# Four local changes of order and buffers in a two-layer hybrid backbone kernel: last quarters, layer entry, MLP entry, final tiles

## The chip, the cores and the metric

The kernel runs on one Trainium2 chip with 8 cores. Each core works on one batch element, and the cores share nothing but the weights that they read. The time is that of the slowest core in device microseconds (us). Engines are named as in the profile: PE is TensorE (matmuls), ACT is ScalarE, DVE is VectorE, POOL is GpSimd and SP is SyncE. PE writes its results to PSUM, which has 8 banks of 128 x 512 f32.

## The reference, cut to what matters

```python
for l in range(DEPTH):                                   # DEPTH = 2
    h_ctx = modulate(rmsnorm(xc, norm1_g[l]), csh1, csc1)
    y_ctx, ctx_states = token_mixers(h_ctx @ w_in[l], *layer_params, zero_states(Bsz))
    h_lat = modulate(rmsnorm(x, norm1_g[l]), sh1, sc1)
    y_lat, _ = token_mixers(h_lat @ w_in[l], *layer_params, ctx_states)
    x = x + g1 * (y_lat @ w_out[l])
    x = x + g2 * sq_relu_mlp(modulate(rmsnorm(x, norm2_g[l]), sh2, sc2), mlp_w1[l], mlp_w2[l])
    if l < DEPTH - 1:
        xc = xc + cg1 * (y_ctx @ w_out[l])
        xc = xc + cg2 * sq_relu_mlp(modulate(rmsnorm(xc, norm2_g[l]), csh2, csc2), mlp_w1[l], mlp_w2[l])
return rmsnorm(x, final_g)
```

There are 2048 latent and 256 context tokens of 1024 features, and the MLP has 4096 hidden features. `token_mixers` holds a gated linear recurrence (RG-LRU), gated linear attention and mLSTM. None of the four changes touches the inside of the mixers, only what stands right before and behind them.

## The kernel before, in words

Every engine's program is written out by hand, in the order in which it runs; semaphores join them. `Sig.up` counts a signal up, `Sig.at` gives what to wait for, and on PE `take(b, signal)` waits until the former reader of PSUM bank b is done and notes the new one.

**A layer** holds the input projections (`lru_in`, `lru_gate_branch`, `low_rank`), the steps of the mixers, and then the MLP part in three passes over tokens (`PASSES`). In layer one a pass has 768 tokens; its parts are 256 and 512 tokens in pass 0, and 384 and 384 in passes 1 and 2. In layer two (latent tokens alone) passes 0 and 1 have two parts of 384, and pass 2 has one part of 512. A pass of the MLP part is:

- the output projection, 8 feature rows x parts, each a chain of 8 matmuls on PE (L571, tile WO), whose result DVE adds to the residual XT (`taken`, L1031);
- the second norm: ACT squares XT into H2 (`squares`), PE sums the squares with a matrix of ones (`sums2`, tile CB), ACT forms the factor RS by Ln and Exp (`factors`), DVE multiplies into one of two tiles TN (`scaled`), and ACT adds the shift into H2 (`shifted`, H<-TN,MOD);
- W1: 32 rows f x parts, a chain of 8 matmuls each (L571, tile RING) in banks 0 to 3; ACT applies ReLU into one of two tiles TM, and DVE squares that into A1Y or A1X (L1023);
- W2: four quarters q, each with two feature rows kt x parts open at once in banks 4 to 7, 32 steps f each (L998); at the end DVE adds the results to XT (L1031, signal `'x'`).

For passes 1 and 2 the output projection and the norm are put behind the quarters of the pass before. For pass 0 nothing stands beside them: PE runs all 16 chains of the projection, both sums, and then W1 row by row.

**Weights** come through a ring of three 1 MB tiles (RING), loaded by POOL's queue when the unit three before has been used (`weights_in`, L1969 for W1 and L1972 for W2).

**After a pass** (`after`): in layer one the squares, sums (`'s1'`, banks 4 and 5), factors and shifts of the next layer's first norm, put into the next pass's W1 rows. For the last pass they stand alone. Then layer two begins: PE has done `lru_in` for chunks 0 to 2 ahead of the sums, and goes on with chunks 3 and 4, which wait for the last shift (`h_ready`), then with the gate branches (bank 5 or 7, emptied by ACT's gelu), the low-rank projection (bank 6) and the second `lru_in`.

In layer two `after` gives the output: per tile of 128 tokens j, PE transposes XT into two banks, DVE copies them into OT (two buffers in turn, L1450), ACT takes the sum of squares (L1914) and Ln and Exp of it, DVE multiplies (L1031, LASTB<-LASTB,SS), and SP sends the tile out (L553). For passes 0 and 1 this lies in the next pass's W1 rows, for pass 2 it stands alone at the end:

```python
                if f % 5 == 2:
                    if p > 0 or j >= 2:
                        e.wait_ge(*d_out[j % 2].at(*((p, j - 2) if j >= 2 else (p - 1, 4 + j))))
                    for half in range(2):
                        e.wait_ge(*pe_fin.at(p, j, half))
                        e.tensor_copy(out=OT[j % 2][:, half * 4:half * 4 + 4, :], ...)
                elif f % 5 == 4:
                    e.wait_ge(*a_fin.at('rs', p, j))
                    stt(OT[j % 2], OT[j % 2], SS[:, 2 + j % 2:3 + j % 2], FG, ALU.mult, ALU.mult)
```

## Time and profile before

| what | value |
|---|---|
| median of 3 runs | 2278.52 us (2276.64 to 2281.74) |
| profiled execution, its own time | 2277.28 us |
| span of its slowest core (core 5) | 2275.7 us |
| spans of the 8 cores | 2263.6 to 2275.7 us |
| mean granted TensorE clock of core 5 | 0.929 |
| busy share of the span: PE, DVE, ACT, POOL | 87%, 49%, 49%, 21% |
| chain that ended last: PE, ACT, DVE, issue, DMA | 74%, 7%, 6%, 6%, 3% |

The span is the time from the first to the last instruction of a core; the execution's own time is 1.6 us more. The granted clock is a share of TensorE's full speed: 1.0 is its upper level of 2.4 GHz, 0.5 its lower level of 1.2 GHz. The chain that ended last is followed back from the last instruction, at each step to what released it. All rows below are of core 5.

### The profile page before, as it was taken

To read this page: it belongs to the slowest core of one execution; us is meant where nothing else is said; L and a number is where in the kernel's file an instruction comes from. 1 tells how busy PE (TensorE), PEld (TensorE's weight loads), DVE (VectorE), ACT (ScalarE), POOL (GpSimd) and SP (SyncE) were. 2 spreads that over 40 slices of the span, in tenths; PEclk is the share of its full clock that TensorE was granted. 3 is DMA by queue.
4 is the path that set the end of the run, shared out by engine and by line. 5 is a ranking of instruction groups with operands and counts; after the bars stand their busy time and mean duration, and the time that the engine had idled before them with its cause. 6 is when DMAs were issued, how large, how long until landed. Compare 5 with 4: busy or idle time off the path is not lost.

```text
span 2275.7 us, 44487 instructions; the slowest of 8 cores (2263.6 to 2275.7 us)
## 1 busy us (share of the span) xinstructions
PE 1985.2 (87%) x15198; PEld 1170.0 (51%) x15198; DVE 1120.4 (49%) x1904; ACT 1107.8 (49%) x2168; POOL 488.6 (21%) x537
## 2 busy tenths in 40 slices
PE   4688999886679999999997889998747999999996
PEld 3345565553346666666653445654424666665543
DVE  5655665676543235234413567667764423532432
ACT  3746678777343035124304678887754312330321
POOL 1122234645401000000101012346460010000010
PEclk9799999997689999999998899999858999999998
DMA  9998887624527657858976112332253756795895
GB/s 200 252 144 92 94 101 121 95 64 122 126 38 100 87 82 146 145 75 151 107 96 110 46 20 20 62 77 56 52 138 88 107 77 84 124 162 75 131 169 90
DMA packets 314233, 234.68 MB, mean 103 GB/s; under 512 B 68704, under 2 KB 288928, under 8 KB 312992
## 3 DMA queue, kind: packets, MB, share of 16 engines
q0 software_dynamic: 263536, 148.34, 51.0%
q1 hardware_dynamic: 41120, 56.23, 8.4%
q10 hardware_dynamic: 9360, 27.26, 3.5%
q8 instruction: 130, 2.13, 0.4%
q14 instruction: 87, 0.71, 0.1%
HBM read 338.19 MB, written 39.06 MB: 166 GB/s over the span
## 4 chain that ended last, share of the span: by engine, by line
PE 74%; ACT 7%; DVE 6%; issue 6%; DMA 3%; POOL 2%; DVEq 0%; ACTq 0%; SPq 0%; POOLq 0%
PE psum L571 46%; PE psum L998 20%; ACT BUF L1491 1%; PE psum L785 1%; DMA ST<-x 1%; DMA RING<-mlp_w 1%; ACT H L1491 1%; PE psum L793 1%; DVE GPL L1034 1%; ACT GRS L1491 1%; POOL LRS L2066 1%; PE psum L765 1%; PE psum L813 1%; DVE TN L1031 1%; ACT LR L1491 1%
## 5 line engine op out<-in xcount | busy, mean ns | idle before, releaser
L571 PE MATMUL psum<-H,RING 128*128 128x384 bf16 (+2 forms) x2816 | 480.4, 333 | 23.3 <-ACT H L1491 21.8
L571 PEld LDWEIGHTS psum<-H,RING 128*128 128x128 bf16 x2816 | 276.6, 98 | 222.2 <-issue 30.9
L998 PE MATMUL psum<-A1Y,RING 128*128 128x384 bf16 (+2 forms) x2112 | 359.4, 331 | 9.1 <-DVE XT L1031 6.2
L1031 DVE SCALAR_TENSOR_TENSOR XT<-psum,MOD,XT 128x384 f32<-128x384 f32 (+2 forms) x176 | 104.3, 626 | 467.7 <-PE psum L998 406.3
L1491 ACT ACTIVATE TM<-psum 128x384 f32<-128x384 f32 (+2 forms) x352 | 175.5, 500 | 295.4 <-PE psum L571 151.5
L998 PEld LDWEIGHTS psum<-A1Y,RING 128*128 128x128 bf16 x2112 | 206.1, 98 | 160.1 <-issue 15.4
L1023 DVE TENSOR_TENSOR A1Y<-TM 128x384 bf16<-128x384 f32 (+2 forms) x264 | 149.5, 570 | 188.4 <-ACT TM L1491 188.1
L1023 DVE TENSOR_TENSOR GSC<-psum,CB 128x1024 bf16<-128x1024 f32 x108 | 131.7, 1220 | 84.5 <-PE psum L765 64.8
L1491 ACT ACTIVATE H<-XT 128x384 bf16<-128x384 f32 (+2 forms) x88 | 42.5, 525 | 266.7 <-DVE XT L1031 266.7
L1972 POOL DMA_DIRECT2D RING<-mlp_w x48 | 54.8, 1141 | 504.2 <-PE psum L998 341.0
L1969 POOL DMA_DIRECT2D RING<-mlp_w x48 | 42.2, 878 | 462.4 <-PE psum L571 339.6
L571 PE MATMUL psum<-BUF,WO 128*128 128x384 bf16 (+2 forms) x704 | 123.8, 339 | 8.1 <-DVE BUF L1031 8.1
L998 PE MATMUL psum<-A1X,RING 128*128 128x384 bf16 (+2 forms) x704 | 121.7, 331 | 0.0
L2044 POOL TENSOR_TENSOR BUF<-GZ,GRS 128x512 bf16<-128x512 f32 (+1 forms) x60 | 76.1, 1269 | 178.8 <-ACT GRS L1491 151.5
L1031 DVE SCALAR_TENSOR_TENSOR TN<-XT,A,RS 128x384 f32<-128x384 f32 (+2 forms) x136 | 80.4, 623 | 43.0 <-ACT RS L1491 21.3
L571 PEld LDWEIGHTS psum<-BUF,WO 128*128 128x128 bf16 x704 | 70.2, 100 | 60.4 <-issue 13.3
L998 PEld LDWEIGHTS psum<-A1X,RING 128*128 128x128 bf16 x704 | 68.9, 98 | 48.9
L1034 DVE TENSOR_TENSOR_SCAN GPL<-RST,GPL 128x512 f32<-128x512 bf16 (+1 forms) x60 | 66.1, 1143 | 46.4 <-ACT GPL L1491 46.4
L1023 DVE TENSOR_TENSOR A1X<-TM 128x384 bf16<-128x384 f32 (+2 forms) x88 | 49.6, 570 | 55.7 <-ACT TM L1491 55.4
L2037 POOL TENSOR_TENSOR MH<-MT 128x256 f32<-128x256 f32 x54 | 49.6, 918 | 105.6 <-DVE MT L1023 100.6
L1491 ACT ACTIVATE BUF<-psum 128x512 bf16<-128x512 f32 (+1 forms) x80 | 43.0, 554 | 59.7 <-PE psum L571 59.3
L1234 DVE TENSOR_TENSOR_SCAN GS<-GU,GDF 128x1152 bf16<-128x1152 f32 (+1 forms) x24 | 63.8, 2697 | 12.1 <-ACT GU L1491 12.1
(226 smaller groups left out, 3266.4 us busy)
## 6 DMA issues: line engine op xcount, KB each, us to landing
RING<-mlp_w POOLq DMA_DIRECT2D x96, 1024.0 KB, 9.5
AH<-ada_w POOLq DMA_DIRECT2D x40, 512.0 KB, 10.5
XT<-xs ACTq DMA_DIRECT2D x5, 3072.0 KB, 15.7
xs<-XL SPq DMA_DIRECT2D x8, 1152.0 KB, 20.9
xs<-XT ACTq DMA_DIRECT2D x3, 3072.0 KB, 19.3
ST<-x SPq DMA_DIRECT2D x16, 512.0 KB, 7.5
LXS<-xc SPq DMA_DIRECT2D x32, 256.0 KB, 3.3
out<-LASTB SPq DMA_DIRECT2D x16, 512.0 KB, 7.0
```

What stands on the lines that cost most here:

```text
L571: inst = e.matmul(out, lhsT=lhsT, rhs=rhs, start=(i == 0), stop=(i == len(pairs) - 1))
L765: inst = e.matmul(ps((3 + h) * 512 + (j * 2 + d) * 128, 128), lhsT=GKD[gi % 2][d][hs, tok], rhs=GQD[gi % 2][d][hs, tok], start=True, stop= ...
L998: inst = e.matmul(ps(b * 512, n), lhsT=v3(RING[i % NR], 256)[:, f % 16, kt * 128:(kt + 1) * 128], rhs=a1t(l, f, t0 - p0, n), start=(f == 0 ...
L1023: return e.tensor_tensor(out=out, in0=in0, in1=in1, op=op)
L1031: return e.scalar_tensor_tensor(out=out, in0=in0, scalar=sc, in1=in1, op0=op0, op1=op1)
L1034: return e.tensor_tensor_scan(out=out, data0=d0, data1=d1, initial=init, op0=ALU.mult, op1=ALU.add)
L1234: e.tensor_tensor_scan(out=GS[gi % 2][d][:, 0:m * NCH], data0=GU[d][:, 0:m * NCH], data1=GDF[d][:, 0:m * NCH], initial=0.0, op0=ALU.add, o ...
L1491: return e.activation(out=out, in_=in_, func=func, **kw)
L1969: e.dma_start(out=v3(RING[i], 512), in_=cols(w1_d[l], u * 512, 512)).then_inc(*d_ring[i].landed(l, p, u))
L1972: e.dma_start(out=v3(RING[i], 256), in_=wm2_d[l][h * 2048:(h + 1) * 2048, q * 256:(q + 1) * 256].rearrange('(f p) c -> p f c', p=128)).the ...
L2037: e.tensor_tensor(out=MH[n % 2][:, 2 * p:2 * p + 2].rearrange('p t h f -> p h t f'), in0=t[:, :, :, 0, :], in1=t[:, :, :, 1, :], op=ALU.ad ...
L2044: e.tensor_tensor(out=Y[:, gi + 2, t0:t0 + w], in0=GZ[n % 2][:, 0:w], in1=GRS[:, 0:w], op=ALU.mult).then_inc(*g_at.up('y', l, n))
```

## The change

Four things, and the diff cut to them. In the diff the new lines of ACT and DVE mirror those of PE.

- **Odd last quarters.** `product_bank` gives the quarters q = 1 and 3 of each layer's last pass banks 0 to 3 and not 4 to 7.
- **Layer two's start.** Of the input projections of layer two, two gate branches and one low-rank projection stand ahead of `lru_in` for chunks 3 and 4; and `h_ready` of chunk 3 now waits for the first part of pass 2 alone.
- **First MLP pass by parts.** In pass 0 of both layers PE projects all of part 0, half of part 1, sums part 0, and projects the rest; W1 begins with rows 0 to 7 of part 0 alone, with the sums of part 1 behind the first of them; DVE and ACT put the norm of part 1 between the first rows of W1.
- **Last tiles.** OT has four buffers; in pass 2 of layer two DVE copies tile j + 1 before it scales tile j, and the transposes of the four tiles go to eight banks (`turn_bank`).

```diff
+def product_bank(l, p, q, kt, s):
+    low = p == len(PASSES[l]) - 1 and q % 2 == 1
+    return (0 if low else 4) + kt * 2 + s
...
-    OT = [LASTB[:, :, 128:256], LASTB[:, :, 256:384]]
+    OT = [LASTB[:, :, 128 + 128 * i:256 + 128 * i] for i in range(4)]
...
-        p = [0, 0, 1, 2, 2][c]
-        return a_mlp.at('h1', l - 1, p, 1, 7)
+        p, s = [(0, 1), (0, 1), (1, 1), (2, 0), (2, 1)][c]
+        return a_mlp.at('h1', l - 1, p, s, 7)
+    def w1_order(p, ns):
+        if p > 0:
+            return [(f, s) for f in range(32) for s in range(ns)]
+        return [(f, s) for s in range(ns) for f in range(8)] + [(f, s) for f in range(8, 32) for s in range(ns)]
+    def op_bank(p, k, s, ns):
+        return (s * 8 + k if p == 0 else k * ns + s) % 4
+    def sums_bank(p, s):
+        return s + 4 if p == 0 else s
+    def turn_bank(p, j, half):
+        return (4 + j * 2 + half) % 8 if p == 2 else 4 + j % 2 * 2 + half
...
-            for c in range(5 if l == 0 else 2):
-                lru_in(0, 3 * l + c)
+            if l == 0:
+                for c in range(5):
+                    lru_in(0, c)
             lru_gate_branch(0, 0)
             lru_gate_branch(0, 1)
             low_rank(0)
+            if l > 0:
+                lru_in(0, 3)
+                lru_in(0, 4)
             lru_gate_branch(0, 2)
...
-            out_proj(0, range(8))
-            sums2(0)
+            out_proj(0, range(8), [0])
+            out_proj(0, range(4), [1])
+            sums2(0, [0])
+            out_proj(0, range(4, 8), [1])
             for p, (p0, pn, subs) in enumerate(passes):
                 ns = len(subs)
-                for f in range(32):
+                for x, (f, s) in enumerate(w1_order(p, ns)):
...
+                    if p == 0 and x == 1:
+                        sums2(0, [1])
+                    for t0, n, _ in subs[s:s + 1]:
+                        b = x % 4
                         take(b, a_mlp, 'rl', l, p, f, s)
...
-                                b = 4 + kt * 2 + s
+                                b = product_bank(l, p, q, kt, s)
                                 if f == 0:
                                     take(b, v_mlp, 'x', l, p, 2 * q + kt, s)
...
-            taken(0, range(8))
-            norm2(0)
+            taken(0, range(8), [0])
+            taken(0, range(4), [1])
+            for k in range(8):
+                scaled('2', 0, 0, k, A2[:, l])
+                if k < 4:
+                    taken(0, [4 + k], [1])
...
+                    if p == 0 and 1 <= x < 5:
+                        scaled('2', 0, 1, 2 * x - 2, A2[:, l])
+                        scaled('2', 0, 1, 2 * x - 1, A2[:, l])
...
-            for f in range(32):
-                after(len(passes) - 1, f)
+            if l < DEPTH - 1:
+                for f in range(32):
+                    after(len(passes) - 1, f)
+            else:
+                last_copies(2, 0)
+                for j in range(4):
+                    if j < 3:
+                        last_copies(2, j + 1)
+                    last_scaled(2, j)
...
+                    if p == 0 and i == 0:
+                        factors('2', 0, 1)
+                    if p == 0 and 1 <= i < 5:
+                        shifted('2', 0, 1, 2 * i - 2)
+                        shifted('2', 0, 1, 2 * i - 1)
```

How the instructions move is shown at three places. On **PE at the start of layer two** (Wx is `lru_in`, Wga the gate branch, Wl the low-rank projection, CB the sums of squares), before:

```order
L571 MATMUL psum<-BUF_65,Wx_89 128x512 x16
L571 MATMUL psum<-BUF_65,CB 128x384 x16
L571 MATMUL psum<-BUF_65,Wx_89 128x512 x16
L571 MATMUL psum<-BUF_65,Wga_91 128x256 x8
L571 MATMUL psum<-BUF_65,Wga_91 128x512 x8
L571 MATMUL psum<-BUF_65,Wl 16x256 x8
L571 MATMUL psum<-BUF_65,Wga_91 128x512 x8
```

and with the change:

```order
L593 MATMUL psum<-BUF_65,Wx_89 128x512 x16
L593 MATMUL psum<-BUF_65,CB 128x384 x16
L593 MATMUL psum<-BUF_65,Wga_91 128x256 x8
L593 MATMUL psum<-BUF_65,Wga_91 128x512 x8
L593 MATMUL psum<-BUF_65,Wl 16x256 x8
L593 MATMUL psum<-BUF_65,Wx_89 128x512 x16
L593 MATMUL psum<-BUF_65,Wga_91 128x512 x8
```

The three chains on Wga and Wl have passed the 16 matmuls of `lru_in` for chunks 3 and 4. On **DVE at the entry to layer one's MLP part**, with the change (XT0 is the residual, TN0 and TN1 the scaled rows of the norm, A1Y the squared ReLU of W1):

```order
L1066 SCALAR_TENSOR_TENSOR XT0_74<-psum,MOD_48,XT0_74 128x256 x8
L1066 SCALAR_TENSOR_TENSOR XT0_74<-psum,MOD_48,XT0_74 128x512 x4
L1066 SCALAR_TENSOR_TENSOR TN0_80<-XT0_74,A2_50,RS_85 128x256
L1066 SCALAR_TENSOR_TENSOR XT0_74<-psum,MOD_48,XT0_74 128x512
L1066 SCALAR_TENSOR_TENSOR TN1_81<-XT0_74,A2_50,RS_85 128x256
...
L1058 TENSOR_TENSOR A1Y0_86<-TM0_78 128x256
L1058 TENSOR_TENSOR A1Y0_86<-TM1_79 128x256
L1066 SCALAR_TENSOR_TENSOR TN0_80<-XT0_74,A2_50,RS_85 128x512
L1066 SCALAR_TENSOR_TENSOR TN1_81<-XT0_74,A2_50,RS_85 128x512
L1058 TENSOR_TENSOR A1Y0_86<-TM0_78 128x256
```

Before, the 16 rows into XT0 alternated between 256 and 512 columns, and the 16 rows into TN0 and TN1 stood behind them all and ahead of every A1Y; now those of 512 columns stand in pairs behind the A1Y rows of W1's chains 1 to 4. On **DVE at the end of the program**, before:

```order
L1450 COPY LASTB_88<-psum 128x4x128 x2
L1031 SCALAR_TENSOR_TENSOR LASTB_88<-LASTB_88,SS_55 128x8x128
L1450 COPY LASTB_88<-psum 128x4x128 x2
L1031 SCALAR_TENSOR_TENSOR LASTB_88<-LASTB_88,SS_55 128x8x128
L1450 COPY LASTB_88<-psum 128x4x128 x2
```

and with the change:

```order
L1494 COPY LASTB_88<-psum 128x4x128 x4
L1066 SCALAR_TENSOR_TENSOR LASTB_88<-LASTB_88,SS_55 128x8x128
L1494 COPY LASTB_88<-psum 128x4x128 x2
L1066 SCALAR_TENSOR_TENSOR LASTB_88<-LASTB_88,SS_55 128x8x128
L1494 COPY LASTB_88<-psum 128x4x128 x2
L1066 SCALAR_TENSOR_TENSOR LASTB_88<-LASTB_88,SS_55 128x8x128 x2
```

The copies of a tile now stand ahead of the scaling of the tile before it.

## Rows read from the trace of the kernel before

**Rows 1.** Chain of waits, layer one's last pass: start us, us, what and how many.

```profile
1119.22 20.81 PE psum L998 x128
1141.98 20.49 PE psum L998 x125
1164.41 20.49 PE psum L998 x125
```

**Rows 2.** Timeline of PE, layer two's last pass: start, us, what, in brackets idle before.

```profile
2206.86 10.30 PE L998 MATMUL psum<-A1Y,RING 128*128 128x512 bf16 x47 [0.28 <-DVE XT L1031]
2217.00 3.62 PE L998 MATMUL psum<-A1X,RING 128*128 128x512 bf16 x16
2222.06 10.30 PE L998 MATMUL psum<-A1Y,RING 128*128 128x512 bf16 x47 [0.28 <-DVE XT L1031]
```

**Rows 3.** Timeline of POOL, one load of the ring in that pass.

```profile
2206.27 1.14 POOL L1972 DMA_DIRECT2D RING<-mlp_w  x1 [7.94 <-PE psum L998]
```

**Rows 4.** DMA issues, loads issued at 2179, 2206 and 2229 us: size, us to landing.

```profile
RING<-mlp_w POOLq DMA_DIRECT2D x1, 1024.0 KB, 18.6
...
RING<-mlp_w POOLq DMA_DIRECT2D x1, 1024.0 KB, 11.8
...
RING<-mlp_w POOLq DMA_DIRECT2D x1, 1024.0 KB, 9.2
```

**Rows 5.** Timeline of PE, start of layer two.

```profile
1232.77 5.84 PE L571 MATMUL psum<-BUF,Wx 128*128 128x512 bf16 x16 [13.07 <-ACT BUF L1491]
...
1242.11 1.90 PE L571 MATMUL psum<-BUF,Wga 128*128 128x512 bf16 x8
```

**Rows 6.** Timeline of ACT, start of layer two: last read of the sums, first gelu.

```profile
1219.79 0.58 ACT L1491 ACTIVATE RS<-psum,EPSC 128x384 f32<-128x384 f32 x1 [1.31 <-PE psum L571]
...
1240.86 1.05 ACT L1491 ACTIVATE BUF<-psum 128x256 bf16<-128x256 f32 x2
```

**Rows 7.** Timeline of PE, entry to the MLP part of both layers.

```profile
607.90 23.29 PE L571 MATMUL psum<-BUF,WO 128*128 128x256 bf16 x128 [4.07 <-DVE BUF L1031]
...
650.30 5.04 PE L571 MATMUL psum<-H,RING 128*128 128x512 bf16 x19 [5.35 <-ACT H L1491]
...
1748.58 3.64 PE L571 MATMUL psum<-H,RING 128*128 128x384 bf16 x13 [3.28 <-ACT H L1491]
```

**Rows 8.** Timeline of DVE, the norm at layer one's entry.

```profile
641.45 0.88 DVE L1031 SCALAR_TENSOR_TENSOR TN<-XT,A,RS 128x256 f32<-128x256 f32 x2 [0.37 <-ACT H L1491]
642.71 1.42 DVE L1031 SCALAR_TENSOR_TENSOR TN<-XT,A,RS 128x512 f32<-128x512 f32 x2 [0.37 <-ACT H L1491]
644.45 1.42 DVE L1031 SCALAR_TENSOR_TENSOR TN<-XT,A,RS 128x512 f32<-128x512 f32 x2 [0.33 <-ACT H L1491]
...
650.53 0.43 DVE L1023 TENSOR_TENSOR A1Y<-TM 128x256 bf16<-128x256 f32 x1 [1.19 <-ACT TM L1491]
```

**Rows 9.** Timeline of ACT at the same place: factor, shifts, first ReLU.

```profile
636.96 0.69 ACT L1491 ACTIVATE RS<-psum,EPSC 128x512 f32<-128x512 f32 x1 [1.37 <-PE psum L571]
...
645.29 1.39 ACT L1491 ACTIVATE H<-TN,MOD 128x512 bf16<-128x512 f32 x2 [0.35 <-DVE TN L1031]
```

**Rows 10.** Stretches: window, its us, busy us of PE, PEld, DVE, ACT, POOL; granted clock; DMA.

```profile
632.00:651.00 19.00, 4.52 (x19) 2.02 (x19) 9.67 (x18) 14.14 (x27) 0.00 (x0) 0.71 0.00 1
...
548.00:607.00 59.00, 28.49 (x211) 14.47 (x211) 39.20 (x65) 34.92 (x59) 37.60 (x36) 0.50 0.62 142
...
2206.00:2252.00 46.00, 42.40 (x192) 18.53 (x192) 4.61 (x8) 0.00 (x0) 4.57 (x4) 1.00 0.84 101
```

**Rows 11.** Timeline of DVE, the last four tiles.

```profile
2253.31 1.29 DVE L1450 COPY LASTB<-psum 128x512 f32<-128x512 f32 x2 [0.99 <-PE psum L963]
2256.74 1.28 DVE L1031 SCALAR_TENSOR_TENSOR LASTB<-LASTB,SS 128x1024 f32<-128x1024 f32 x1 [2.14 <-ACT SS L1491]
...
2270.60 1.28 DVE L1031 SCALAR_TENSOR_TENSOR LASTB<-LASTB,SS 128x1024 f32<-128x1024 f32 x1 [2.14 <-ACT SS L1491]
```

**Rows 12.** Timeline of ACT, the first of them: sum of squares.

```profile
2254.80 1.03 ACT L1914 ACTIVATE psum<-LASTB 128x1024 f32<-128x1024 f32 x1 [65.68 <-DVE LASTB L1450]
```

More of the change, by code:

```diff
@@ L421, in program @@
     d_wo = sig('d_wo'); d_ring = [sig('d_ring%d' % i) for i in range(NR)]
-    d_out = [sig('d_out%d' % i) for i in range(2)]
+    d_out = [sig('d_out%d' % i) for i in range(4)]
     pe_x = sig('pe_x'); pe_ada = sig('pe_ada'); pe_norm = sig('pe_norm'); pe_lr = sig('pe_lr')
@@ L935, in out_proj, with sums2 @@
                     for s, (t0, n, _) in enumerate(subs):
-                        b = (k * len(subs) + s) % 4
+                        if s not in parts:
+                            continue
+                        b = op_bank(p, k, s, len(subs))
                         take(b, v_mlp, 'xo', l, p, k, s)
                         chain(ps(b * 512, n), [(WO[:, g, k * 128:(k + 1) * 128], Y[:, g, t0:t0 + n]) for g in range(8)]).then_inc(*pe_mlp.up('op', l, p, k, s))
-            def sums2(p):
+            def sums2(p, parts=(0, 1)):
                 for s, (t0, n, _) in enumerate(passes[p][2]):
+                    if s not in parts:
+                        continue
                     o = t0 - passes[p][0]
+                    b = sums_bank(p, s)
                     e.wait_ge(*a_mlp.at('sq2', l, p, s))
-                    take(s, a_mlp, 'ln2', l, p, s)
-                    chain(ps(s * 512, n), [(ONESb, H2[k][:, o:o + n]) for k in range(8)]).then_inc(*pe_mlp.up('s2', l, p, s))
+                    take(b, a_mlp, 'ln2', l, p, s)
+                    chain(ps(b * 512, n), [(ONESb, H2[k][:, o:o + n]) for k in range(8)]).then_inc(*pe_mlp.up('s2', l, p, s))
             def after(p, f):
@@ L1410, in vector_program, with taken @@
             passes = PASSES[l]
-            def taken(p, ks):
+            def taken(p, ks, parts=(0, 1)):
                 subs = passes[p][2]
@@ L1415, in taken @@
                     for s, (t0, n, s_) in enumerate(subs):
+                        if s not in parts:
+                            continue
                         x = XT[p % 2][:, k, t0 - passes[p][0]:t0 - passes[p][0] + n]
@@ L1445, in after @@
                 if f % 5 == 2:
-                    if p > 0 or j >= 2:
-                        e.wait_ge(*d_out[j % 2].at(*((p, j - 2) if j >= 2 else (p - 1, 4 + j))))
-                    for half in range(2):
-                        e.wait_ge(*pe_fin.at(p, j, half))
-                        e.tensor_copy(out=OT[j % 2][:, half * 4:half * 4 + 4, :], in_=v3(ps((4 + j % 2 * 2 + half) * 512, 512), 128)).then_inc(*v_fin.up('c', p, j, half))
-                elif f % 5 == 4:
-                    if p == 0 and j == 0:
-                        e.wait_ge(*d_fg.at())
-                    e.wait_ge(*a_fin.at('rs', p, j))
-                    stt(OT[j % 2], OT[j % 2], SS[:, 2 + j % 2:3 + j % 2], FG, ALU.mult, ALU.mult).then_inc(*v_fin.up('y', p, j))
@@ L1457, in vector_program, with last_copies @@
-            taken(0, range(8))
-            norm2(0)
+                    last_copies(p, j)
+                elif f % 5 == 4:
+                    last_scaled(p, j)
+            def last_copies(p, j):
+                if j >= 4:
+                    e.wait_ge(*d_out[j % 4].at(p, j - 4))
+                elif p > 0:
+                    e.wait_ge(*d_out[j].at(p - 1, j + 4 if j < 2 else j))
+                for half in range(2):
+                    e.wait_ge(*pe_fin.at(p, j, half))
+                    e.tensor_copy(out=OT[j % 4][:, half * 4:half * 4 + 4, :], in_=v3(ps(turn_bank(p, j, half) * 512, 512), 128)).then_inc(*v_fin.up('c', p, j, half))
@@ L1922, in scalar_program @@
             tokens(1)
-            norm2a(0)
-            norm2b(0)
+            squares('2', 0, 0, range(8))
+            squares('2', 0, 1, range(2))
+            factors('2', 0, 0)
+            for k in range(8):
+                shifted('2', 0, 0, k)
+                if k < 6:
+                    squares('2', 0, 1, [2 + k])
             for p, (p0, pn, subs) in enumerate(passes):
                 ns = len(subs)
-                for f in range(32):
-                    for s, (t0, n, _) in enumerate(subs):
-                        i = f * ns + s
+                order = w1_order(p, ns)
+                for i, (f, s) in enumerate(order):
+                    for t0, n, _ in subs[s:s + 1]:
                         e.wait_ge(*pe_mlp.at('w1', l, p, f, s))
                         if i >= 2:
-                            e.wait_ge(*v_mlp.at('a', l, p, (i - 2) // ns, (i - 2) % ns))
+                            e.wait_ge(*v_mlp.at('a', l, p, *order[i - 2]))
                         elif p > 0:
```

45 lines of the change are left out of this document (24 added, 21 removed).

## Prediction

> **What bounds the kernel now.** I read the table of the profile first: PE is busy for 87% of the span and is 74% of the chain that ended last, so a change pays only where PE stands still, or behind PE's end. Then I looked in the timeline of PE for such pauses and found five places that the change touches.
>
> Between the quarters of layer one's last pass PE starts 22.43 us apart, though a quarter's 128 matmuls take 20.81 [rows 1]: PE waits there until DVE has emptied the banks. In layer two's last pass the distance is 15.20 us [rows 2], and 64 matmuls at the 0.2157 us that 47 of them show (2217.00 less 2206.86) are 13.80. At the start of layer two PE rests 13.07 us for ACT's shifts [rows 5], with gate branches and low-rank projections behind it in its program that need none of what it waits for. At the entry to the MLP part 42.4 us pass from the first matmul of the projection (607.90) to the first W1 chain of part 1 (650.30) [rows 7], and in the last 19 of them PE is busy for 4.52 [rows 10]. At the end of the program four tiles go through PE, DVE, ACT and DVE one after the other, (2270.60 - 2256.74) / 3 = 4.62 us for each [rows 11].
>
> PE's chains of eight matmuls are priced from the same rows: 20.81 / 128 is 0.163 us for 384 columns, so a chain is 1.30; 0.2157 for 512 gives 1.73, and half of that, 0.87, is taken for 256.
>
> **Odd last quarters.** Nothing is added. Quarters 1 and 3 take banks 0 to 3, whose last readers are ReLUs that ended a quarter before; quarter 2 finds banks 4 to 7 empty for a whole quarter. Three waits go in each layer: 3 x (22.43 - 20.81) = 4.9 us and 3 x (15.20 - 13.80) = 4.2 us, all on the path, together **9.1 us**. In layer one the next layer's `lru_in` now finds its banks 0 to 2 used by quarter 3. It waits some tenths for DVE, ahead of a longer wait for ACT's squares, and so costs nothing. In layer two the next thing to be late is the ring. The load issued at 2206.27 lands 11.8 us later [rows 3, 4], at 2218.1. Without the pauses PE asks for it at 2205.3 + 2 x 6.9 = 2219.1 (2205.3 is the end of the unit whose slot it takes), and it has 1.0 us to spare. Bounds for the layer two part: 0, if the loads come 4 us later, and 4.2.
>
> **Layer two's start.** Three chains (0.87 + 1.73 + 0.87 = 3.5 us) go into the rest of 13.07. Their bank is free when ACT has read the second sum, at 1219.79 + 0.58 = 1220.4 [rows 6], and even at twice the price they end by 1227.4. `lru_in` for chunk 3 follows in the rest too. For chunk 4 PE still starts at 1232.77, now with 8 matmuls and not 16. What is late next is ACT: its first gelu stands behind the reads of all five chunks, and the third gate branch needs the bank that this gelu empties. Before, the gelu started 2.3 us after the end of `lru_in` (1240.86 less 1238.6) [rows 5, 6]. Now `lru_in` ends at 1232.77 + 3.5 (at the low clock) = 1236.2, the gelu starts at 1238.5, and the third gate branch at some 1239.0; before it was 1242.11. That is 3.1 us. The rest of 2.8 us ahead of it may leave PE's clock low: after the rest of 13.07 the first 16 matmuls took 365 ns each and not 216 [rows 5], 2.4 us in all. I take off half of that: **2.0 us**. The bounds are 0 (all of the gain goes into the clock) and 5.2 (no wait for the gelu: three chains and chunk 3).
>
> **First MLP pass by parts.** No instruction is added or taken away; five kinds change their order on three engines. By hand for layer one: the projection's 23.29 us [rows 7] and the sum of part 0 in its midst (0.87) end at 632.1. DVE's last row into XT takes 0.75 (from a pair's 1.42 [rows 8]). Behind it stand the last four rows of part 0's norm, two pairs of 1.26 (642.71 less 641.45 [rows 8]), among which ACT squares two rows of part 1, 0.5 each: 636.5. The first W1 chain and the sum of part 1 follow, 0.87 + 1.73: 639.2. Ln and Exp of 0.69 and 0.63 [rows 9] with their hand-overs, 1.6: 640.8. Then come four rounds, in each of which DVE's square (0.43), its first TN (0.75), ACT's two shifts (1.39) and ACT's next ReLU (some 0.4) follow one another, since each stands behind the other in a program or in a buffer: with hand-overs 3.1 us, where a pair alone had 1.74 (644.45 less 642.71) [rows 8, 9]. That makes 653.3, and part 1's first W1 chain starts at 653.5, 3.2 us later than the 650.30 of before. But by then seven more chains of part 0 are done, 7 x 0.87 = 6.1 us: a gain of 2.9. For layer two, with 384 columns in both parts, the same steps give 1753.1 against 1748.58, and 7 x 1.30 = 9.1 us done: a gain of 4.6. PE waits in short pieces there, and in the 19 us of before its mean granted clock was 0.71 [rows 10]; seven chains at the low level would take 18.2 us in layer two, where their cover is 13.8. I take off 2.0 for that: **5.5 us**. The bounds are -2 (all chains at the low level) and 11 (rounds hardly dearer than a pair). On the ring: tile 0 is given back after 12 chains and its next content is needed 12 chains later, some 17 us in layer one, against the 9.2 to 11.8 us of a load [rows 4].
>
> **Last tiles.** DVE's scaling of tile 0 stays at 2256.74; the copies of tile 1 lie in DVE's wait of 2.14 [rows 11]. From there DVE has one scaling and one pair of copies for each tile, 2.4 us, and ACT's block of four steps takes 1.94 with its hand-overs (2254.80 to DVE's 2256.74) [rows 11, 12], so DVE sets the pace. Scalings start at 2259.1 and 2261.5; for the last one ACT's block starts behind the last copies at 2261.7, and it starts at 2263.7, not at 2270.60. Four output transfers follow each other by 2.4 us, not 4.6, for which I take off 0.1: **6.8 us**. The bounds are 4.5 (3.1 us for each tile) and 7. For the output of passes 0 and 1 the third and fourth buffer take waits from DVE that PE did not feel; costed at nothing, and if they come back PE still has its banks.
>
> **Sum**: 9.1 + 2.0 + 5.5 + 6.8 = 23.4 us off the profiled execution's own 2277.28 is 2253.9, so **2254**. The median of the runs is 1.2 us above that execution, less than the sum is good for.
>
> **The rivals.**
> - *The rounds eat the gain at the MLP entry* (with the clock at its low level for all of the 14 chains, 0 is left of 5.5): 2259.5. For it speaks that the rounds are my own construction, with no row that shows them. Chance 0.15.
> - *The rounds are cheap*: DVE and ACT overlap more than in my chain of steps, and 11 us come, 2248. Chance 0.10.
> - *The ring becomes the bound in layer two's last pass.* The load issued at 2179 took 18.6 us where the last one took 9.2 [rows 4]; output tiles of pass 1 go out beside the former. If four buffers send them closer together, loads come later and the 4.2 us are lost: 2258. Against it: from 2206 on no output is left, and the margin is 1.0 us. Chance 0.08. The Trainium skill (DMA: Bandwidth & Descriptors, "Issuing engines are not separate DMA queues") speaks for this one: transfers started by SyncE and by GpSimd run on the same 16 engines and interleave. By that rule the sum would be 19.2 us, this rival's.
> - *Slower.* PE keeps its low clock after the MLP entry, since part 0's chains come in short bursts. Every us at 0.5 costs half a us, so 23.4 + 4.6 of loss need 56 us more at that level than before, 28 in each layer: from there the change is slower, and at 35 in each it gives 2277.3 + 11.6 = 2289. For it: in the 59 us ahead of the first MLP entry the clock stays at 0.50 while PE is busy for 28.49 [rows 10]. Against it: behind the entry W1 has full banks, and in the last pass of layer two, where each quarter begins with two short waits, the clock stays at 1.00 for 46 us [rows 10]. Chance 0.02. The Trainium skill (TensorE: Matmul & The Clock Gate, "A second HAM failure mode: psum-queue depth-cycling") states the rule behind it: short idle spells at the hand-over of PSUM banks make the clock swing between its two levels. With that rule the trace does not agree in the last pass; by it this rival's 2289 would be the sum.
> - *The change does not do what it says*: another wait holds PE at each of the places, and nothing comes, 2276. Chance 0.02.
>
> **How the numbers follow.** The forecast has 0.63, with a range of its own from 2250 to 2259. To 2247 and 2263 the other cases on the fast side come in, and 0.15 is left out on both sides. A measurement can tell some 0.2% or 4.6 us from no change. Faster by more than that has 0.96, within it 0.02, slower 0.02.
>
> **What would show it.** In the profile after, quarters of the last passes should start 20.8 and 13.8 us apart. PE should run three chains on Wga and Wl at about 1221, relative to the old times, and the third gate branch some 2 to 3 us earlier, counted from the end of the last quarter. W1's first chain on part 1 should start 45.6 us after the projection's first matmul in both layers, with eight chains of part 0 done. The last scalings should start 2.4 us apart, and the end be 12 us behind the first of them. I am wrong if the rounds last much more or less than 3.1 us, if loads of the ring show up as releasers in the last quarters, or if the granted clock stays at 0.5 behind the entries.

## The result, and the profile after

The changed kernel is faster: the ratio of its time to that of the kernel before is 0.9899, with a 95% interval of 0.9877 to 0.9921. At 2278.52 us that is 2255.5 us, 23 us less. The profiled execution took 2257.67 us, with a span of 2256.1 us on its slowest core (core 2) and a mean granted clock of 0.936 there, where core 5 had 0.929 before. Executions in which the cores of one die ran at a lower clock than the others are left out of all ratios; of the changed kernel's six, two are left.

The spans of single cores scatter by tens of us, also in stages that no edit touches. So I cut every trace into the same stages, by the start of the matmul that opens each, and took the mean over the 8 cores. The column "again" is another profiled execution of the unchanged kernel before.

| stage, mean of 8 cores, us | before | again | after | change |
|---|---|---|---|---|
| start to the projection of layer one | 599.89 | 603.37 | 604.99 | +5.10 |
| projection to first W2, layer one | 127.30 | 127.20 | 123.99 | -3.31 |
| on to the last pass's W2 | 384.80 | 384.80 | 384.80 | 0 |
| last pass's W2, layer one | 87.93 | 87.93 | 83.04 | -4.89 |
| on to the third gate branch of layer two | 36.03 | 35.90 | 31.28 | -4.75 |
| on to the mixers' first matmul | 34.81 | 34.81 | 36.49 | +1.68 |
| mixers of layer two | 430.46 | 430.37 | 431.04 | +0.58 |
| projection to first W2, layer two | 124.86 | 125.05 | 120.77 | -4.09 |
| on to the last pass's W2 | 356.45 | 357.62 | 357.79 | +1.34 |
| last pass's W2, layer two | 61.34 | 60.92 | 58.02 | -3.32 |
| last W2 matmul to the end | 25.11 | 25.11 | 18.27 | -6.84 |

The stages that the change touches give 4.89 + 4.75 - 1.68 + 3.31 + 4.09 + 3.32 + 6.84 = 25.5 us. The others add 7.0 us, so in these two profiles the mean span falls by 18.5. The repetition of the kernel before shows 3.5 and 1.2 us more in two of the same places without any change, so most of the 7.0 is taken for chance.

Now the lines that answer to those of before. The timeline of PE in the last pass of layer one (start us, us, what):

```profile
1121.10 15.76 PE L1033 MATMUL psum<-A1Y,RING 128*128 128x384 bf16 x96
1136.70 5.36 PE L1033 MATMUL psum<-A1X,RING 128*128 128x384 bf16 x32
1141.90 15.76 PE L1033 MATMUL psum<-A1Y,RING 128*128 128x384 bf16 x96
...
1162.70 15.76 PE L1033 MATMUL psum<-A1Y,RING 128*128 128x384 bf16 x96
```

The quarters start 20.80 us apart where it was 22.43 [rows 1], and no row has a wait in brackets. In this layer PE now stands at no quarter's start. The start of layer two on the same engine:

```profile
1204.85 4.49 PE L593 MATMUL psum<-BUF,Wx 128*128 128x256 bf16 x24 [0.38 <-DVE XT L1066]
1212.74 2.76 PE L593 MATMUL psum<-BUF,CB 128*128 128x384 bf16 x16 [3.41 <-ACT BUF L1550]
1216.32 2.76 PE L593 MATMUL psum<-BUF,Wga 128*128 128x256 bf16 x16 [0.82 <-ACT RS L1550]
1219.01 1.04 PE L593 MATMUL psum<-BUF,Wl 128*16 128x256 bf16 x8
1222.58 1.89 PE L593 MATMUL psum<-BUF,Wx 128*128 128x512 bf16 x8 [2.52 <-DVE TN L1066]
1228.58 3.46 PE L593 MATMUL psum<-BUF,Wx 128*128 128x512 bf16 x8 [4.11 <-ACT BUF L1550]
1234.75 3.16 PE L593 MATMUL psum<-BUF,Wga 128*128 128x512 bf16 x8 [2.72 <-ACT BUF L1550]
```

The rest of 13.07 us [rows 5] has become 0.82, 2.52 and 4.11 us, with the three chains and `lru_in` for chunk 3 between them, and a rest of 2.72 us is new behind chunk 4. But chunk 4's eight matmuls take 3.46 us where chunk 3's took 1.89: they run at the lower clock, and so does the third gate branch. What PE waits for in the last of these rests stands in ACT's timeline:

```profile
1232.13 0.78 ACT L1550 ACTIVATE XC<-psum,PRM 128x512 f32<-128x512 f32 x1 [0.87 <-PE psum L593]
1232.93 1.28 ACT L1550 ACT_TABLE_LOAD   x1
1234.22 0.87 ACT L1550 ACTIVATE BUF<-psum 128x256 bf16<-128x256 f32 x2
```

The gelu stands behind the read of chunk 4 and behind a table load of 1.28 us. The Trainium skill (ScalarE: Activation LUTs, "What ACT_TABLE_LOAD costs") has about 1283 ns for such a load, whatever the table, and the trace agrees with 1.28 us. It adds a drain of about 1380 ns for a switch between tables; the trace does not agree with that here, since the read ends at 1232.91 and the gelu starts at 1234.22. In the kernel before, this load stood there too, ahead of its gelu, and is part of the 2.3 us that I had counted from the end of `lru_in` to the gelu.

The entry to layer one's MLP part, on PE and then on DVE:

```profile
611.92 16.71 PE L593 MATMUL psum<-BUF,WO 128*128 128x256 bf16 x96 [4.07 <-DVE BUF L1066]
...
640.64 1.28 PE L593 MATMUL psum<-H,RING 128*128 128x256 bf16 x8 [4.24 <-ACT H L1550]
641.72 3.36 PE L593 MATMUL psum<-H,CB 128*128 128x512 bf16 x8
644.92 4.53 PE L593 MATMUL psum<-H,RING 128*128 128x256 bf16 x40
649.94 1.03 PE L593 MATMUL psum<-H,RING 128*128 128x256 bf16 x8 [0.49 <-ACT TM L1550]
652.88 1.03 PE L593 MATMUL psum<-H,RING 128*128 128x256 bf16 x8 [1.91 <-ACT TM L1550]
658.49 21.86 PE L593 MATMUL psum<-H,RING 128*128 128x512 bf16 x105 [4.57 <-ACT H L1550]
```

```profile
647.31 1.41 DVE L1066 SCALAR_TENSOR_TENSOR TN<-XT,A,RS 128x512 f32<-128x512 f32 x2
649.90 0.43 DVE L1058 TENSOR_TENSOR A1Y<-TM 128x256 bf16<-128x256 f32 x1 [1.19 <-ACT TM L1550]
650.24 1.41 DVE L1066 SCALAR_TENSOR_TENSOR TN<-XT,A,RS 128x512 f32<-128x512 f32 x2
```

The rounds last 650.24 - 647.31 = 2.93 us, in which DVE rests 1.19 for the next ReLU. Part 1's first W1 chain starts 658.49 - 611.92 = 46.6 us after the projection's first matmul (45.8 in the mean over cores; 46.4 in layer two), and eight chains of part 0 are behind it. The sum of part 1 took 3.36 us, the longest of the eight cores (2.4 to 2.8 on the others); at the upper level such a chain takes 1.89, as a run below shows. The granted clock of these stretches (window, its us, busy us of PE, PEld, DVE, ACT, POOL; clock; DMA share and GB/s) shows the same:

```profile
641.00:645.00 4.00, 4.00 (x16) 1.76 (x14) 0.43 (x1) 0.38 (x1) 0.00 (x0) 0.57 0.00 0
645.00:650.00 5.00, 4.51 (x42) 3.81 (x41) 1.85 (x4) 3.24 (x6) 0.00 (x0) 1.00 0.00 2
650.00:655.00 5.00, 2.01 (x16) 1.33 (x16) 3.40 (x6) 2.63 (x5) 0.00 (x0) 0.99 0.01 3
655.00:659.00 4.00, 0.51 (x2) 0.27 (x3) 2.04 (x4) 2.60 (x6) 0.00 (x0) 0.50 0.00 0
659.00:662.00 3.00, 3.00 (x9) 1.03 (x8) 0.90 (x3) 0.38 (x1) 0.00 (x0) 0.54 0.00 0
662.00:665.00 3.00, 3.00 (x15) 1.37 (x14) 1.14 (x2) 1.19 (x2) 0.00 (x0) 1.00 0.00 0
```

The clock is low in two stretches. One follows the rest of 4.24 us ahead of W1's first chain, the other begins in the rest of 4.57 us ahead of part 1's; in the first rounds, from 645 to 655, it is at 0.99 to 1.00. The kernel before has a low stretch in the same place, behind its rest of 5.35 us ahead of part 1's first chain [rows 7] (core 5):

```profile
650.00:655.00 5.00, 4.70 (x19) 2.18 (x20) 0.81 (x2) 1.18 (x4) 0.00 (x0) 0.64 0.02 3
655.00:660.00 5.00, 5.00 (x33) 3.05 (x32) 1.95 (x5) 1.81 (x4) 0.00 (x0) 1.00 0.00 0
```

Last, DVE in the final tiles:

```profile
2240.56 2.48 DVE L1494 COPY LASTB<-psum 128x512 f32<-128x512 f32 x4 [0.99 <-PE psum L994]
2243.98 1.28 DVE L1066 SCALAR_TENSOR_TENSOR LASTB<-LASTB,SS 128x1024 f32<-128x1024 f32 x1 [0.94 <-ACT SS L1550]
2245.18 1.28 DVE L1494 COPY LASTB<-psum 128x512 f32<-128x512 f32 x2
2246.38 1.27 DVE L1066 SCALAR_TENSOR_TENSOR LASTB<-LASTB,SS 128x1024 f32<-128x1024 f32 x1
2247.58 1.28 DVE L1494 COPY LASTB<-psum 128x512 f32<-128x512 f32 x2
2248.77 1.27 DVE L1066 SCALAR_TENSOR_TENSOR LASTB<-LASTB,SS 128x1024 f32<-128x1024 f32 x1
2250.99 1.28 DVE L1066 SCALAR_TENSOR_TENSOR LASTB<-LASTB,SS 128x1024 f32<-128x1024 f32 x1 [0.94 <-ACT SS L1550]
```

The first three scalings are 2.40 us apart with no rest between them, and the fourth follows 2.22 behind, where they were 4.62 apart with one of 2.14 each [rows 11], and the end comes 12.1 us behind the start of the first.

### The profile page after: what moved, and what is told of

Its sections match the earlier page's. It is cut to its first block, busy times and chain, and to the rows that moved or that the text cites. A ratio compares the mean times of both kernels' runs of the same rounds, so it can differ in the third digit from the quotient of the medians.

```text
span 2256.1 us, 44490 instructions; the slowest of 8 cores (2236.6 to 2256.1 us)
## 1 busy us (share of the span) xinstructions
PE 1981.9 (88%) x15198; PEld 1170.7 (52%) x15198; DVE 1123.0 (50%) x1904; ACT 1107.3 (49%) x2168; POOL 487.8 (22%) x537
## 4 chain that ended last, share of the span: by engine, by line
PE 71%; ACT 8%; issue 7%; DVE 7%; DMA 5%; POOL 2%; DVEq 0%; ACTq 0%; POOLq 0%; SPq 0%
PE psum L593 44%; PE psum L1033 20%; ACT BUF L1550 1%; DMA AH<-ada_w 1%; DMA RING<-mlp_w 1%; PE psum L811 1%; DMA ST<-x 1%; ACT LR L1550 1%; ACT LE L1550 1%; DMA LHB<-hf 1%; ACT GRS L1550 1%; PE psum L819 1%; DVE GPL L1069 1%; POOL LRS L2135 1%; DVE LE L1069 1%
## 5 line engine op out<-in xcount | busy, mean ns | idle before, releaser
L593 PEld LDWEIGHTS psum<-BUF,WO 128*128 128x128 bf16 x704 | 71.0, 101 | 60.4 <-issue 12.1
L1269 DVE TENSOR_TENSOR_SCAN GS<-GU,GDF 128x1152 bf16<-128x1152 f32 (+1 forms) x24 | 63.8, 2699 | 12.1 <-ACT GU L1550 12.1
```

The source lines that it names most:

```text
L593: inst = e.matmul(out, lhsT=lhsT, rhs=rhs, start=(i == 0), stop=(i == len(pairs) - 1))
L1269: e.tensor_tensor_scan(out=GS[gi % 2][d][:, 0:m * NCH], data0=GU[d][:, 0:m * NCH], data1=GDF[d][:, 0:m * NCH], initial=0.0, op0=ALU.add, o ...
```

## The experiments

My theory was the sum of the prediction, with one thing in doubt from the first look: whether the clock had cost what I took off for it. The rivals were that one part hides the loss of another, and that the ring takes back what the last quarters give. Each run was timed beside the kernel before on its own chip, where that took 2282 to 2285 us, and each ratio is to that; the stages of each run come from one profiled execution.

**The kernel before, once more.** It shows how far the unchanged stages scatter.

> The kernel before once more, for a second profile. If the 5.1 us by which the first stage (up to the projection of layer one) was longer in the profile after than before is chance, this profile's mean over the cores lies somewhere between the two (599.9 and 605.0 us) or beside them, with unchanged code. If it is the change's doing by a way I do not see, this profile shows 599.9 within 1 us.

It took 2281.71 us. The stages are in the table above: those that the change touches agree within 0.5 us, and the start of the program is 3.5 us longer. So the stages can tell parts apart that the whole time can't.

**The quarters alone**, in the kernel before:

```diff
-                                b = 4 + kt * 2 + s
+                                b = product_bank(l, p, q, kt, s)
```

> Before plus product_bank alone. My theory: 4.9 us less in layer one's last pass (83.04 for 87.93 in the mean over the cores between the first and last W2 matmul), and in layer two's last pass 4.2 less in W2 if loads of the ring keep up, or 3.3 as in the changed kernel if a load of the ring takes the place of the waits. If the ring loses time because the four output buffers send tiles closer together, the 4.2 come here in full, since the buffers are the two of before. Total 2270.

The ratio is 0.9953 (0.9935 to 0.9972), 10.7 us. The last passes got 4.87 and 3.57 us shorter. What I had not foreseen is a further gain of 1.43 us behind layer one's last quarter. In the mean over the cores half of it lies in the sums of squares, 8 + 8 matmuls on CB, which took 5.00 us in the kernel before and take 4.28 here, and half in what follows, above all in the 16 matmuls of `lru_in` for chunks 3 and 4. On core 5 the former took 4.11 and take 4.13, and the latter took 5.84 and take 4.92. No instruction of theirs is changed. The matmuls are the same and only their durations differ, so I read this as the clock's: the work behind the last quarter is shifted in time, and more of it falls where the clock is high.

**Layer two's start alone**, in the kernel before: the order of PE's projections and `h_ready`, as in the diff of the change.

> Before plus the new order at the start of layer two alone. My theory: the third gate branch 4.8 us earlier behind the last quarter and the mixers' first matmul 3.1 us earlier, as in the changed kernel, since this place has no part in the other three changes; the difference of 1.7 us is TensorE's low clock behind the rests. The rival, that quarters in other banks or a shorter rest play into it, wants less than 2 or more than 4 us. Total 2275.

The ratio is 0.9989 (0.9974 to 1.0005), not told from 1 by the whole time. The stages show it: 4.12 us less to the third gate branch, 1.59 more behind it, 2.53 in all, where I had expected 4.8 and 3.1. The 1.59 are the clock again: third gate branch and low-rank projection took 3.57 and 2.97 us on core 2, and 1.90 and 1.89 before.

**The MLP entry taken out** of the changed kernel:

```diff
-        return [(f, s) for s in range(ns) for f in range(8)] + [(f, s) for f in range(8, 32) for s in range(ns)]
+        return [(f, s) for f in range(32) for s in range(ns)]
...
-            out_proj(0, range(8), [0])
-            out_proj(0, range(4), [1])
-            sums2(0, [0])
-            out_proj(0, range(4, 8), [1])
+            out_proj(0, range(8))
+            sums2(0)
```

and the same on ACT and DVE.

> The changed kernel with the old order at the MLP entry. My theory: the stretch from the projection's first matmul to the first W2 matmul of pass 0 goes back from 124.0 and 120.8 us to 127.3 and 124.9 (means over the cores), and the total rises by 7.4 us to about 2263. The rival, that the entry's gain is given back in the passes behind it, wants a rise of less than 4.

The ratio is 0.9926 (0.9898 to 0.9955). The entries took 126.57 and 124.52 us where the changed kernel has 123.99 and 120.77, so this part is worth 2.6 and 3.7 us, 6.3 and not the expected 7.4; the kernel before, without the other three parts, took 0.7 and 0.3 us more than this run in the same stages. The other stages kept their gains but for 0.8 us at layer two's start, and nothing was given back in the passes behind.

**The last tiles taken out** of the changed kernel (two buffers, old order, old banks for the transposes):

```diff
-    OT = [LASTB[:, :, 128 + 128 * i:256 + 128 * i] for i in range(4)]
+    OT = [LASTB[:, :, 128:256], LASTB[:, :, 256:384]]
...
-                last_copies(2, 0)
                 for j in range(4):
-                    if j < 3:
-                        last_copies(2, j + 1)
+                    last_copies(2, j)
                     last_scaled(2, j)
```

> The changed kernel with two output buffers, the old banks for the transposes and copy and scaling of a tile in turn. My theory: the end, from the last W2 matmul on, goes back from 18.3 to 25.1 us, and nothing else moves by more than its spread; the output buffers of passes 0 and 1 are worth nothing. The rival, that two more buffers disturb or help the ring, wants layer two's W2 of the last pass to leave 57.0 to 58.5 us (mean over the cores).

The ratio is 0.9921 (0.9901 to 0.9940). The end went back to 25.12 us, and layer two's last pass took 58.33 against 58.02. So four buffers neither help nor disturb the ring there by more than its spread. DVE's timeline has the old shape:

```profile
2246.34 1.29 DVE L1066 SCALAR_TENSOR_TENSOR LASTB<-LASTB,SS 128x1024 f32<-128x1024 f32 x1 [2.13 <-ACT SS L1546]
2247.55 1.28 DVE L1492 COPY LASTB<-psum 128x512 f32<-128x512 f32 x2
2250.96 1.29 DVE L1066 SCALAR_TENSOR_TENSOR LASTB<-LASTB,SS 128x1024 f32<-128x1024 f32 x1 [2.13 <-ACT SS L1546]
```

**Two rounds of four rows** where the change has four of two, on DVE and likewise on ACT:

```diff
-                    if p == 0 and 1 <= x < 5:
-                        scaled('2', 0, 1, 2 * x - 2, A2[:, l])
-                        scaled('2', 0, 1, 2 * x - 1, A2[:, l])
+                    if p == 0 and x in (1, 3):
+                        for k in range(2 * x - 2, 2 * x + 2):
+                            scaled('2', 0, 1, k, A2[:, l])
```

> The changed kernel with the norm of part 1 in two rounds of four rows (behind W1's chains 1 and 3) and not in four of two. If a round is dear because DVE's square, first TN, ACT's shifts and the next ReLU stand in one chain, then two rounds of four rows cost 2 x (2.9 + 1.7) = 9.3 us in layer one for 4 x 2.94 = 11.8 before, and the stretch from the projection to W2 gets shorter by some 2 us in each layer (122 and 119). If the entry waits for something else (the clock, the sums of part 1), it stays at 124.0 and 120.8.

2253.42 us, ratio 0.9864 (0.9847 to 0.9881). The entries took 121.80 and 118.56 us, 2.2 less in each. DVE shows why:

```profile
643.60 1.41 DVE L1066 SCALAR_TENSOR_TENSOR TN<-XT,A,RS 128x512 f32<-128x512 f32 x2
645.33 1.41 DVE L1066 SCALAR_TENSOR_TENSOR TN<-XT,A,RS 128x512 f32<-128x512 f32 x2 [0.32 <-ACT H L1550]
647.93 0.76 DVE L1058 TENSOR_TENSOR A1Y<-TM 128x256 bf16<-128x256 f32 x2 [1.19 <-ACT TM L1550]
648.61 1.41 DVE L1066 SCALAR_TENSOR_TENSOR TN<-XT,A,RS 128x512 f32<-128x512 f32 x2
```

A round of four rows takes 648.61 - 643.60 = 5.01 us, two rounds of two took 5.87. The turn from ACT's ReLU to DVE (1.19) is paid once for four rows. That makes 1.7 of the 2.2 us; in the mean over the cores part 1's first chain starts 1.8 and 1.7 us earlier in the two layers, and the other 0.4 and 0.5 lie behind it.

**Gelus ahead of the last chunk's read** on ACT, in both layers; it is meant for layer two's start:

```diff
-            for c in range(5):
+            for c in range(4):
                 conv_middle(0, c)
             gelu(0, 0)
             gelu(0, 1)
+            conv_middle(0, 4)
```

> The changed kernel with ACT's first two gelus ahead of its read of chunk 4 in both layers. In the changed kernel the third gate branch waits for the first gelu, which stands behind the read of chunk 4 and a table load of 1.28 us. If that is the wait, the third gate branch follows lru_in for chunk 4 at once, and it starts some 2.5 us earlier in layer two: 28.8 for 31.3 us behind the last quarter, and the total is 2 us lower. If the clock is what counts there, the chains that then start sooner run at its low level and the mixers begin no earlier (67.8 us behind the last quarter, as now).

2259.5 us, ratio 0.9895 (0.9878 to 0.9913). The start of layer two got 0.99 + 1.45 = 2.44 us shorter. The whole time doesn't show it: the interval is 4 us to either side, and unchanged stages were 3 us longer in this profile. The third gate branch came 0.99 us earlier and not 2.5 as expected. Half a us of the difference lies in the sums of squares, which took 4.06 us in this profile and 3.55 in the changed kernel's, with no edit there. For the rest, on core 2 a rest of 1.17 us is left of 2.72, since the table load still stands ahead of the gelu. The gate branch behind it runs at the upper level:

```profile
1224.08 3.36 PE L593 MATMUL psum<-BUF,Wx 128*128 128x512 bf16 x8 [4.11 <-ACT BUF L1550]
1228.61 1.89 PE L593 MATMUL psum<-BUF,Wga 128*128 128x512 bf16 x8 [1.17 <-ACT BUF L1550]
```

**PE kept busy at layer two's start**: the first low-rank chain computed nine times, in PE's rests; the last one, behind chunk 4, is the one used, where the changed kernel has its only one ahead of chunk 3.

```diff
+                again(3)
                 lru_in(0, 3)
+                again(3)
                 lru_in(0, 4)
+                again(2)
                 low_rank(0)
```

> The changed kernel with the first low-rank chain computed nine times over, three times ahead of lru_in for chunk 3, three ahead of that for chunk 4 and three behind it (the last one counts), so that PE has work in its rests. If 1.7 us of the start's gain are lost to the low clock, the granted clock stays at 1.0 there, lru_in for chunk 4 takes 1.9 and not 3.5 us, and the mixers begin 2 to 3 us earlier than the 67.8 behind the last quarter. If the clock has no part in it, the extra chains gain nothing or cost what they delay DVE, 0 to 2 us.

2255.98 us, ratio 0.9878 (0.9861 to 0.9896); the start of layer two got 0.26 + 1.69 = 1.95 us shorter. The matmuls of `lru_in` for chunks 3 and 4 and of the third gate branch, on every core that has a full record, run at the upper level:

```profile
1218.30 2.79 PE L593 MATMUL psum<-BUF,Wl 128*16 128x256 bf16 x24
1222.48 1.89 PE L593 MATMUL psum<-BUF,Wx 128*128 128x512 bf16 x8 [1.40 <-ACT BUF L1560]
```

So of the changed kernel's time at this place, 2 us were the clock's, or 2.5 if counted from the end of the sums of squares, which stand ahead of the added chains and took half a us more here.

**PE kept busy at the MLP entries**: eleven chains on constants in an unused bank, their results never read, three ahead of W1's first chain and then

```diff
+                    if p == 0 and 6 <= x <= 8:
+                        filler([1, 2, 4][x - 6])
```

> The changed kernel with eleven chains of eight matmuls (256 columns, constants, an unused bank, result never read) put into PE's waits at both MLP entries: three ahead of the first W1 chain, one and two ahead of the seventh and eighth, and four ahead of part 1's first. What is computed stays the same. Theory 'the clock costs at the entries': in the changed kernel the sum of part 1 took 3.36 us where 512 columns take 1.73, and the first W1 chains of part 1 about 1.7 us more than at the upper level, so with PE kept busy 2.5 to 3.3 us go in layer one's stage from the projection to W2 (123.99 to about 121) and about as much in layer two's (120.77 to about 118). Rival 'DVE and ACT set the pace, the low clock lies in their cover': nothing goes, or the added chains cost up to 1 us in each layer.

The ratio is 0.9879 (0.9855 to 0.9902). The entries took 120.26 us (3.73 less) and 119.46 (1.31 less). In layer one the sum of part 1 took 1.89 us and not 3.36:

```profile
635.65 1.03 PE L593 MATMUL psum<-H,RING 128*128 128x256 bf16 x8 [1.61 <-ACT H L1558]
636.52 1.89 PE L593 MATMUL psum<-H,CB 128*128 128x512 bf16 x8
```

The clock costs at the entries, and mostly in layer one, where 121 was expected; the rival, that DVE and ACT cover it, is out there. In layer two 118 was expected, and the part ahead of part 1's first chain did not get shorter (46.66 us against 46.44), only what follows.

**Two rounds and gelus ahead together**, both edits as above.

> The changed kernel with two rounds of four norm rows at the MLP entries and the gelus ahead of the last chunk's read at layer two's start, without any added matmul. Both gains are at different places, so they should add up: stage from the projection to W2 121.8 and 118.6 us (2.2 less each), last W2 of layer one to layer two's first mixer chain 65.3 (2.4 less). In all some 6.8 us off the changed kernel, about 2248.5, ratio to the kernel before about 0.9869. If the gelus' gain is eaten by what follows (their run alone was 2259.5), 2251.

2252.11 us, ratio 0.9860 (0.9841 to 0.9880). The entries took 2.20 and 2.60 us less than in the changed kernel, and the start of layer two 2.27. The gains add up, as expected.

**Both, and PE kept busy at all three places.**

> As rounds_gelu, and with PE kept busy in its waits at layer two's start (eight low-rank chains) and at the MLP entries (eleven chains each). Theory: the clock's share adds to the shorter waits only in part, since shorter waits leave it less to cost: another 1 to 2 us at layer two's start and 1 to 2 us in each entry, 2244 or so. Rival: the added chains now come late, since the waits that covered them are shorter; then at the entries nothing is gained against rounds_gelu or up to 1 us each is lost, 2249 to 2251.

2251.93 us, ratio 0.9858 (0.9840 to 0.9875), the same as without the added chains. In layer one's entry they gain another 1.17 us, at layer two's start 0.25, and in layer two's entry they cost 1.24, since the rests that covered them are now shorter. Here the rival holds in part, and the simpler kernel with two rounds and gelus ahead is the one to keep: by its ratio it is 9 us faster than the changed kernel, though the two did not run on the same chip; by its stages it is 7.

## Why the prediction was right, and where it was not

The forecast was 2254.0 and the result is 2255.5. All four parts paid at the places and by the waits worked out for them, and the sum of 23.4 us stands against 25.5 in the stages touched. That the total lies within 1.5 us is in part luck: one term came 0.9 us under its forecast, two came 1.1 and 1.9 over, and the single profiles scatter by more than that in stages that no edit touches. Point by point:

- **Quarters, 9.1 us.** Measured 4.89 + 3.32 = 8.2, and 4.87 + 3.57 alone. Layer one is as worked out, 3 x 1.63. Layer two gave 0.9 less. DVE's waits are gone as forecast (3.21 us of PE's rests in that pass before, none after), but loads of the ring still end waits of PE there. On core 5 of the changed kernel, whose last pass is among the longest:

```profile
2182.13 3.61 PE L1033 MATMUL psum<-A1Y,RING 128*128 128x512 bf16 x16 [1.79 <-DMA RING<-mlp_w]
...
2189.76 7.07 PE L1033 MATMUL psum<-A1Y,RING 128*128 128x512 bf16 x32 [0.56 <-DMA RING<-mlp_w]
2198.85 5.30 PE L1033 MATMUL psum<-A1Y,RING 128*128 128x512 bf16 x16 [2.03 <-DMA RING<-mlp_w]
```

The pass, from its first W2 matmul to its last, took 61.6 us on core 5 and 62.1 on core 4, as much as before (61.1 and 60.2), and 56.0 to 57.7 on the six others. Core 5 lost 4.38 us to the ring and core 4 lost 4.93, where they had lost 1.70 and 0.64 before, and behind the last of these rests 16 matmuls took 5.30 us and not 3.61. But the kernel before had such waits too, 0.64 to 2.87 us by core, here in core 5's first quarter:

```profile
2189.58 7.07 PE L998 MATMUL psum<-A1Y,RING 128*128 128x512 bf16 x32 [1.21 <-DMA RING<-mlp_w]
2198.34 3.61 PE L998 MATMUL psum<-A1Y,RING 128*128 128x512 bf16 x16 [1.70 <-DMA RING<-mlp_w]
2206.20 0.38 PE L998 MATMUL psum<-A1Y,RING 128*128 128x512 bf16 x1 [0.79 <-DVE XT L1031]
```

The wait of 1.21 lies ahead of the pass's first W2 matmul and isn't counted. In the mean over the cores the waits for the ring in this pass are 1.72 us before and 1.44 in its repetition, 1.96 in the changed kernel, 1.89 with the quarters alone and 2.22 with two buffers. So the ring took back some 0.2 to 0.5 us, and the slower matmuls behind its waits took a part of the rest of the 0.9; a loss of 4.2 us, the rival's, did not come. The prediction's sign of being wrong, loads of the ring as releasers in the last quarters, did come, but it stood in the trace of before already and so could tell nothing. The margin of 1.0 us was worked out for one load of one core, while the late loads are those that the first two quarters use, asked for earlier. The four buffers are not the cause: with two the pass was no shorter (58.33). Why those two cores were late in this execution is open; with the quarters alone core 1 had the longest pass, and with two buffers core 7.
- **Layer two's start, 2.0 us.** Measured 4.75 - 1.68 = 3.07, of which 1.43 belong to the quarters by their own run and 2.53 to this part by its own; the two runs add up to more than the change has, so they are not independent: both move work against the clock's level. Of the 4.75 us, 1.45 lie in the sums of squares, which took 5.00 us in the mean before and 3.55 after with no edit there; the prediction had no such term. The other 3.3 are near its own 3.1 for the order of the chains. On core 2 the third gate branch starts 6.17 us after `lru_in` for chunk 4, where I had worked out 6.2 (1239.0 less 1232.77). The clock's share behind the rests was 2.0 to 2.5, by the run with the low-rank chains, where I had taken off half of 2.4. So the 2.0 us forecast for this part stand against 2.5 or 3.1, with two errors in it that partly cancel. The wait for the gelu was named rightly.
- **MLP entry, 5.5 us.** Measured 3.31 + 4.09 = 7.4. The two steps that I could work out were near: part 1's first chain starts 3.2 us later in layer one, as forecast (42.57 to 45.76 in the mean), and 5.3 later in layer two, where I had 4.5; what follows is 6.5 and 9.4 us shorter, where I had 6.1 and 9.1. Rounds last 2.93 us, not 3.1. What was mis-sized is the term "I take off 2.0 for that", a guess and not a sum of rows: 7.5 without it would have been right. The clock does cost there, 3.7 us in layer one and 1.3 in layer two by the run with added chains. But the kernel before paid as well: in layer one its sum of part 1 took 2.4 to 2.8 us on six cores and 1.89 on two, and on core 5 the clock was 0.64 behind its rest. Estimated from the stages, its stretch from part 1's first chain on would be the 76.2 us (layer one) and 72.8 (layer two) of the run with added chains and seven chains more, 82.3 and 81.9, and it took 84.7 and 83.7. With 0.5 for the sum of part 1 in layer one (2.4 in the mean, less 1.89), that is some 4.8 us paid before, against 5.0 after. So I charged the change for a cost that it largely moved. By the run that takes the part out it is worth 6.3 us and not 7.4, so the term's true size lies between 0.1 and 1.2. The rivals that the rounds are cheap or that they eat the gain did not come.
- **Last tiles, 6.8 us.** Measured 6.84, and 6.86 by taking the part out.
- **Slower by the clock.** It did not come. Behind the entries the granted clock is back at 1.00 within some us, and over the whole span it is higher than before.

## What to carry to other kernels

A rest on one engine is worth what can be moved into it, less what its clock takes: here 2 to 2.5 us at layer two's start and 3.7 in an entry. Such a loss is read from the duration of a matmul form whose price at the upper level is known, not from a mean clock. Before charging a change for such a loss, look whether the kernel before pays it already. When two engines pass work in turn (here DVE's norm rows and ACT's ReLUs), the turn has a price of its own, 1.19 us each, so hand over four rows at a time and not two. And a margin of 1 us on one transfer of one core says little for eight: look first at how long PE already waits for such transfers on each of them.

## What the runs showed of the hardware

- Rests of 4.24 and 4.57 us were each followed by a stretch at the lower level (0.57 and 0.54 granted), but so was one of 2.03 us on core 5, after which 16 matmuls took 5.30 us and not 3.61:

```profile
2199.00:2203.00 4.00, 4.00 (x12) 1.49 (x11) 0.00 (x0) 0.00 (x0) 0.00 (x0) 0.57 1.33 163
```

  A rest of 2.52 us at layer two's start was not, on core 2 (1.89 us for the eight matmuls behind it), and was on core 5 of the run with this part alone (3.16). In one execution of the kernel before, the same 16 matmuls of the sums of squares took 5.28 us on six cores and 4.1 to 4.2 on two; in the changed kernel they took 2.76 on four and 4.3 to 4.4 on four. The same program so loses the clock at other places on other cores, and an edit moves where: I read the quarters' 1.43 us behind the last pass as that. The length of the rest alone doesn't tell it.
- Eleven chains of matmuls whose results nobody reads took 3.7 us off an entry of 124. Where their rests were shorter they cost 1.2.
- The ring's waits differ by core: in layer two's last pass of one execution they come to 1.1 us on core 2 (0.45 and 0.63) and to 4.4 us on core 5; in the kernel before to 0.64 us on core 4 and 2.87 on core 6. The Trainium skill (DMA: Bandwidth & Descriptors, "Issuing engines are not separate DMA queues") has transfers of all issuing engines share the same 16 DMA engines. By that the output tiles should matter to these waits; in the run with two buffers they did not measurably, and no run here took the output away.
